# Laying out a mixer's small weights on GpSimd instead of VectorE, beside the state-space core

**Profile.** How to read it: one execution, slowest core, us unless ns; L and a number is a source line. 1 busy time by engine, 2 the same in 40 slices (tenths; PEclk the granted TensorE clock), 3 DMA queues, 4 the chain that set the end, 5 groups by cost and what they waited for, 6 DMA issues and landing times.

```text
span 2430.2 us, 33037 instructions
## 1 busy us (share of the span) xinstructions
PE 2377.9 (98%) x11655; PEld 1939.3 (80%) x11655; DVE 1469.2 (60%) x2142; ACT 1078.0 (44%) x1456; POOL 202.8 (8%) x239
## 2 busy tenths in 40 slices
PE   8999999999999999999999999999999999999999
PEld 6766888888778878888888777888888867888887
DVE  7986654532677646554226867887533686687722
ACT  5345533332555645333225644554423573454421
POOL 2010100000100011000005111000011322000000
PEclk9999999999999999999999999999999999999999
DMA  7331233333222222333334103333334302233331
GB/s 176 70 96 49 82 99 92 101 90 101 71 82 74 78 70 87 95 96 94 94 105 114 56 10 87 104 104 95 93 98 119 101 10 70 87 104 95 91 95 65
DMA packets 403511, 212.30 MB, mean 87 GB/s; under 512 B 19411, under 2 KB 398935, under 8 KB 403431
## 3 DMA queue, kind: packets, MB, share of 16 engines
q1 hardware_dynamic: 397111, 199.65, 28.6%
q0 software_dynamic: 5984, 11.53, 2.0%
q10 hardware_dynamic: 336, 0.05, 0.0%
HBM read 204.38 MB, written 4.19 MB: 86 GB/s over the span
## 4 chain that ended last, share of the span: by engine, by line
PE 84%; DVE 11%; ACT 2%; issue 1%; DVEq 1%; DMA 0%; ACTq 0%; SPq 0%
PE bank L687 69%; PE bank L733 4%; DVE tmp L1958 2%; PE bank L737 2%; DVE w_lo L1926 2%; PE bank L1316 1%; DVEq L1955 1%; DVE small L2711 1%; PE bank L763 1%; PE bank L1290 1%; PE bank L1258 1%; PE bank L1182 0%; PE bank L1128 0%; DVE tmp L1967 0%; PE bank L1219 0%
## 5 line engine op out<-in xcount | busy, mean ns | idle before, releaser
L1926 DVE TENSOR_TENSOR w_lo<-w_raw,w_hi 128x1024 fp32r<-128x1024 f32 x380 | 472.3, 1243 | 522.8 <-ACT w_hi L1390 518.2
L687 PE MATMUL bank<-h_hi,w_hi 128*128 128x512 f32 x1840 | 726.5, 395 | 2.2 <-DVEq L1955 1.2
L687 PE MATMUL bank<-h_lo,w_hi 128*128 128x512 f32 x1840 | 717.9, 390 | 0.0
L687 PE MATMUL bank<-h_hi,w_lo 128*128 128x512 f32 x1840 | 717.6, 390 | 0.0
L1390 ACT ACTIVATE w_hi<-w_raw 128x1024 fp32r<-128x1024 f32 x380 | 401.7, 1058 | 628.1 <-PE bank L687 610.7
L687 PEld LDWEIGHTS bank<-h_hi,w_hi 128*128 128x128 f32 x1840 | 346.6, 188 | 77.5 <-issue 3.8
L687 PEld LDWEIGHTS bank<-h_lo,w_hi 128*128 128x128 f32 x1840 | 346.2, 188 | 72.5
L687 PEld LDWEIGHTS bank<-h_hi,w_lo 128*128 128x128 f32 x1840 | 346.5, 188 | 72.1 <-issue 1.9
L687 PE MATMUL bank<-hid_hi,w_hi 128*128 128x512 f32 x704 | 273.9, 389 | 0.0
L687 PE MATMUL bank<-hid_hi,w_lo 128*128 128x512 f32 x704 | 273.9, 389 | 0.0
L687 PE MATMUL bank<-hid_lo,w_hi 128*128 128x512 f32 x704 | 273.9, 389 | 0.0
(11 more groups left out here) (469 smaller groups left out, 2873.6 us busy)
## 6 DMA issues: line engine op xcount, KB each, us to landing
w_raw<-in_ffn_w SPq DMA_DIRECT2D x120, 512.0 KB, 3.8
w_raw<-in_w_up SPq DMA_DIRECT2D x88, 512.0 KB, 3.8
w_raw<-in_c_w_in SPq DMA_DIRECT2D x32, 512.0 KB, 4.0
w_raw<-in_w_down SPq DMA_DIRECT2D x32, 512.0 KB, 3.6
w_raw<-in_w_in SPq DMA_DIRECT2D x28, 512.0 KB, 3.9
w_raw<-in_w_o SPq DMA_DIRECT2D x16, 512.0 KB, 3.6
w_raw<-in_ab_w_in SPq DMA_DIRECT2D x12, 512.0 KB, 6.1
w_raw<-in_ffn_w SPq DMA_DIRECT2D x16, 384.0 KB, 3.2
```

The lines of the kernel that those rows point to most:

```text
L687: mm = nc.tensor.matmul(out[:], w[:, s, k], v[:, kt], start=(kt == 0 and w is w_hi and v is hi), stop=(kt == sum(slabs) - 1 and v is lo))
L1926: nc.vector.tensor_tensor(w_lo[:, s], w_raw[:, s], w_hi[:, s].bitcast(F32), ALU.subtract).then_inc(lo_done, 1)
```

**Starting point.**

| | us |
|---|---|
| median of 3 runs | 2430.03 (2429.65 to 2431.97) |
| the profiled execution | 2432.05 |
| its span | 2430.2 |
| TensorE busy | 2377.9 (98%) |
| VectorE busy | 1469.2 (60%) |
| ScalarE busy | 1078.0 (44%) |
| GpSimd busy | 202.8 (8%) |

**Computes.**

```python
def mixer_ab(x, w_in, conv_w, conv_b, wq, wk, wv, w_if, b_if, mh_gain, skip, ...):
    proj = x @ w_in
    xm, zm, us = proj[..., :512], proj[..., 512:1024], proj[..., 1024:]
    xc = jax.nn.silu(causal_dwconv(xm, conv_w, conv_b))
    # wq, wk, wv: 128 blocks of 4 x 4, each on 4 neighbouring channels
    q, k = blocks(xc, wq), blocks(xc, wk) * (128 ** -0.5)
    v = blocks(xm, wv)
    gates = jnp.concatenate([q, k, v], axis=-1) @ w_if + b_if      # 8 columns
    h = mlstm_chunkwise(q, k, v, gates[..., :4], gates[..., 4:])
    hn = normalized(h) * mh_gain
    out_m = (hn + skip * xc) * jax.nn.silu(zm)
    y = jax.nn.gelu(s5_ssm(us, ...))                               # state-space core
    out_s = y * jax.nn.sigmoid(y @ w_glu + b_glu)
    return jnp.concatenate([out_m, out_s], axis=-1) @ w_out
```

**Change tried.** GpSimd takes over the layout, and the low halves of slabs 14 and 15. It forms the gate sums as soon as it has started the loads of the core's input; writes the gate weights when VectorE has finished the core's tables (`tables_ready`; `gate_w` lies in their scratch memory); makes the low half of slab 14 when its high half is there; and, when the high half of slab 15 is there, lays out the blocks and makes the low half of slab 15. VectorE goes from `s5_core` directly to the convolution, and waits for GpSimd's work behind it. The sums of four that were reductions on VectorE are additions on GpSimd. Two semaphores are joined in one (`first_turned`) to make room for another.

```diff
+CORE_SLAB = 14
@@ GpSimd, after the loads of u_step are started
+            def laid(ins):
+                ins.then_inc(pool_part, 1)
+                n(pool_part)
+
+            def settle():
+                pool.wait_ge(pool_part, n.now(pool_part))
+
+            def gate_sums():
+                pool.wait_ge(lstm_in, 16 * 9)
+                laid(nc.gpsimd.tensor_tensor(lstm_wif[:], lstm_w4[:].rearrange("p v k e -> p (v k) e").unsqueeze(3)
+                                             .to_broadcast([P, 12, 4, 8]), lstm_wif[:], ALU.mult))
+                laid(nc.gpsimd.tensor_tensor(value_mean, lstm_w4[:, 2, :, 0], lstm_w4[:, 2, :, 1], ALU.add))
+                settle()
+                laid(nc.gpsimd.tensor_tensor(gate_sum, lstm_wif[:, :, 0], lstm_wif[:, :, 1], ALU.add))
+                for e in (2, 3):
+                    laid(nc.gpsimd.tensor_tensor(value_mean, value_mean, lstm_w4[:, 2, :, e], ALU.add))
+                    settle()
+                    laid(nc.gpsimd.tensor_tensor(gate_sum, gate_sum, lstm_wif[:, :, e], ALU.add))
+                settle()
+                laid(nc.gpsimd.tensor_scalar(value_mean, value_mean, -1.0 / P, None, ALU.mult))
+                laid(nc.gpsimd.tensor_scalar(gate_sum[:, 4:8], gate_sum[:, 4:8], float(P) ** -0.5, None, ALU.mult))
+                settle()
+
+            def gate_weights():
+                into = gate_w[:].rearrange("p k (v g) -> p k v g", v=2)[:, :, :, 0:M_HEADS]
+                q_part, k_part, v_part = (gate_sum[:, 4 * v:4 * v + 4].rearrange("p k (v g) -> p k v g", v=2) for v in range(3))
+                pool.wait_ge(tables_ready, 1)
+                laid(nc.gpsimd.memset(gate_w[:], 0.0))
+                settle()
+                laid(nc.gpsimd.tensor_tensor(into[:, 0:4], k_part, q_part, ALU.add))
+                laid(nc.gpsimd.tensor_copy(into[:, 4:8], v_part))
+
+            def lay_out():
+                for v in (2, 0, 1):
+                    laid(nc.gpsimd.tensor_tensor(lstm_bd[:, v].rearrange("p t (n e) -> p t n e", e=4),
+                                                 lstm_w4[:, v].unsqueeze(2).to_broadcast([P, 4, 32, 4]),
+                                                 quad.unsqueeze(1).unsqueeze(3).to_broadcast([P, 4, 32, 4]), ALU.mult))
+                    if v == 2:
+                        settle()
+                        for k in range(4):
+                            laid(nc.gpsimd.tensor_scalar(lstm_bd[:, 3, k], lstm_bd[:, 2, k], value_mean[:, k:k + 1], None, ALU.add))
+                settle()
+                pool.drain().then_inc(laid_out, 1)
+
+            def low_of_slab(slab):
+                s = slab % RING
+                nc.gpsimd.tensor_tensor(w_lo[:, s], w_raw[:, s], w_hi[:, s].bitcast(F32), ALU.subtract).then_inc(lo_done, 1)
+
+            gate_sums()
+            gate_weights()
+            pool.wait_ge(hi_done, CORE_SLAB + 1)
+            low_of_slab(CORE_SLAB)
+            pool.wait_ge(hi_done, CORE_SLAB + 2)
+            lay_out()
+            low_of_slab(CORE_SLAB + 1)
+            pool.drain().then_inc(laid_out, 1)
             pool.wait_ge(ys_ready, 1)
@@ VectorE, end of s5_prepare
+                flag(tables_ready)
@@ VectorE, s5_core
                 for i in range(4):
                     turn_back(i)
-                    if i < 2:
-                        only_split(1)
-
-            def lay_out():
...
+                at["split"] += 2
+                n(hi_done, 2)
+                n(slab_done, 2)
@@ VectorE, lstm_heads
+                dve.wait_ge(laid_out, n(laid_out))
                 split()
@@ VectorE, ab
                 s5_core()
-                lay_out()
                 convolve()
+                dve.wait_ge(laid_out, n(laid_out))
                 lower_exponents()
```

More of the change, by code:

```diff
@@ L275, in program @@
         gate_sum = small[:, 152:152 + 96].rearrange("p (m g) -> p m g", m=12)
-        gate_terms = tmp[:, 0, 0:12 * 32].rearrange("p (m e g) -> p m e g", m=12, e=4)
         c_q = m("c_q", [P, SEQ], 16)
@@ L353, in program @@
             sem(k) for k in ("x_dev_ready", "x_hat_ready", "x_hat_turned", "x_raw_turned", "x_ready"))
-        s5_rows_turned = sem("s5_rows_turned")
-        gains_turned, par_turned, par_ready = sem("gains_turned"), sem("par_turned"), sem("par_ready")
+        first_turned, par_turned, par_ready = sem("first_turned"), sem("par_turned"), sem("par_ready")
         eps_ready = sem("eps_ready")
@@ L398, in program @@
         us_stored, us_loaded, us_back, ys_stored, ys_loaded = (sem(k) for k in ("us_stored", "us_loaded", "us_back", "ys_stored", "ys_loaded"))
+        tables_ready = sem("tables_ready")
         late_in, us_ready, ys_ready = sem("late_in"), sem("us_ready"), sem("ys_ready")
@@ L812, in _ @@
                     pe.wait_ge(gains_in, 16 * row_dmas[gains_in])
-                    nc.tensor.transpose(take(7)[:, 0:GAINS], rows[0:GAINS, 0], ident[0:GAINS, 0:GAINS]).then_inc(gains_turned, 1)
+                    nc.tensor.transpose(take(7)[:, 0:GAINS], rows[0:GAINS, 0], ident[0:GAINS, 0:GAINS]).then_inc(first_turned, 1)
                     for k in range(4):
@@ L854, in project @@
                 pe.wait_ge(s5_rows_in, 16 * 5)
-                nc.tensor.transpose(take(3)[:, 0:2 * GROUPS], s5_rows[:], ident[0:2 * GROUPS, 0:2 * GROUPS]).then_inc(s5_rows_turned, 1)
+                nc.tensor.transpose(take(3)[:, 0:2 * GROUPS], s5_rows[:], ident[0:2 * GROUPS, 0:2 * GROUPS]).then_inc(first_turned, 1)
                 product(h_hi, h_lo, [KD], 4)
@@ L2045, in s5_prepare @@
                 aim = par[:, ROWS["a_im"]:ROWS["a_im"] + GROUPS]
-                dve.wait_ge(s5_rows_turned, 1)
+                dve.wait_ge(first_turned, 2)
                 step(nc.vector.tensor_copy(par[:, ROWS["a_re"]:ROWS["a_re"] + 2 * GROUPS], bank[3][:, 0:2 * GROUPS]))
@@ L2916, in _ @@
                 if t == 1:
-                    dve.wait_ge(gains_turned, 1)
+                    dve.wait_ge(first_turned, 1)
                     step(nc.vector.tensor_copy(par[:, 0:GAINS], bank[7][:, 0:GAINS]))
```

**Outcome.** Run time stayed within half a per cent, up by 0.23%.

| | before | after |
|---|---|---|
| median, us | 2430.96 (14 runs, 2429.57 to 2432.43) | 2435.83 (14 runs) |
| profiled execution, us | 2432.05 | 2436.42 |
| its span, us | 2430.2 | 2434.6 |
| TensorE busy, us | 2377.9 | 2379.8 |
| VectorE busy, us | 1469.2 | 1469.2 |

The ratio is 1.0023, with a 95% interval of 1.0015 to 1.0030: slower by 4.9 us between the medians (3.6 to 7.3 by the interval). The before runs of this table include those made beside the new kernel.

The account below looks back on a forecast made before the run. The prediction took VectorE as the bound up to the first exit product, then TensorE until 138.7 us. Overlap of +4.4 us less a 1.5 us wait gave +2.9 us: 2432.5 us, range 2428.6 to 2437.

Parts of the forecast that it names:

- The gain has a ceiling of 1.5 us, the wait behind the convolution: First layer, before the last gate products: only TensorE's 1.46 us wait for the late convolution closes, gaining at most 1.5 us.
- GpSimd beside VectorE delays the first exit product, and all behind it: Before 124.3 us: GpSimd work overlapping VectorE makes the exit products 4.4 us later, and all that follows shifts by that.
- 0.6 us lost per us of overlap, on two thirds of 11 us: 4.4 us: Before 124.3 us: 11 us of GpSimd work slows VectorE's instructions reading two SBUF operands, about two thirds of its work there.
- The sum, +2.9 us, and 2432.5 us: Whole kernel: +4.4 us of delay less 1.5 us of closed wait gives +2.9 us, predicted as 2432.5 us.
- within 0.2% (77%): Whole kernel: the time stays within 0.2% of the kernel before, given a 77% chance.
- the side that had 19%: Whole kernel: slower than the kernel before by over 0.2%, given a 19% chance.
- A longer TensorE wait near 122 us could cost clock: TensorE's wait near 122 us: if longer, it could also cost clock; this was the tail, with no separate size.

**Why the prediction was right, and where its size was off.**

The main cause of the slower time, shown: GpSimd's instructions that read two tensors from SBUF (its multiplications and subtractions, not its additions of a column value) stop VectorE's instructions with two SBUF inputs until they end, and in the change such stops lie in four places on the way to the state-space core's first exit product. They add 4.9 of the 5.85 us by which that product starts later; 0.09 us were lost beside the additions of a column value, 0.28 us are a new drain and trifles, and 0.57 us lie ahead of all new work and come and go between traces. With every one of GpSimd's arithmetic instructions replaced by writes, and all order and waits kept, the kernel took 2429.88 us instead of 2435.83, and the product started at 124.29 us as in the kernel before (124.32).

- *The gain has a ceiling of 1.5 us, the wait behind the convolution.* Right. The wait of 1.46 us before the last gate products is gone, and the projections are 1.66 us less late than the exit products (4.19 against 5.85). With only writes on GpSimd the whole gain was 1.2 us in the median, not clear of noise, and the projections started 1.70 us earlier than before. Taking 7.5 us from VectorE could not bring more, since TensorE is bound by its own exit products for the 14.4 us in which they run.
- *GpSimd beside VectorE delays the first exit product, and all behind it.* Right in kind. Putting all but the gate sums after the first part of rotating back, with all work still on GpSimd, moved the product from 130.17 to 126.39 us.
- *0.6 us lost per us of overlap, on two thirds of 11 us: 4.4 us.* This is the term whose model was wrong. The row that it rested on (a subtraction of 1.47 us where 1.22 is usual, beside 0.39 us of GpSimd) reads as a slowdown by 0.6, but fits a full stop as well: GpSimd ended at 244.71 and the subtraction at 245.79, 1.08 us later, and in the change's trace a VectorE instruction of the same size also ended 1.08 us after the GpSimd instruction that had stopped it. The change shows the full stop: one 64-column scan of 2.37 us instead of 0.26. Nor does all of GpSimd's busy time count. Its four additions of a column value, 3.05 us in the profile, cost the scans beside them 0.09 us (1.66 against 1.57), and what VectorE reads from PSUM went on at 0.68 us. The traces give 1.66 (gate sums) + 2.07 (low half of slab 14) + 0.58 and 0.60 (block expansions) + 0.09 (column additions) = 5.0 us of stops, and 0.28 us for the new drain and trifles. That 4.4 came so near to 5.0 is in part luck: GpSimd was busy for 14.5 us ahead of the first exit product, not 11, and lost VectorE 5.0 / 14.5 = 0.35 us per us of it, not 0.6 x 2/3 = 0.4; a rate for each us is not what the stops follow.
- *The sum, +2.9 us, and 2432.5 us.* Measured +4.9 (3.6 to 7.3): 2435.83 us lies inside the stated range of 2428.6 to 2437, 3.3 us above the forecast. Of the three outcomes the most likely one by the forecast, within 0.2% (77%), was missed by a little: the ratio is 1.0023, on the side that had 19%, with an interval (1.0015 to 1.0030) that reaches over the border. The stops and the drain less the returned wait give 5.0 + 0.3 - 1.7 = 3.6 us, the lower end of the measured interval. In the profiled pair the rest can be followed: the 0.57 us from ahead of all new work make it 4.2 at the projections; a fall of the clock that only the old kernel's trace has (0.72 granted from 196 to 202 us) takes 1.6 off, and one that only the new kernel's has (0.57 from 888 to 892 us) puts 1.7 on, which gives the 4.4 us between the spans. Such falls lay elsewhere in other traces, and the change does not act there. What makes up the rest of the 4.9 us between the medians stays open.
- *A longer TensorE wait near 122 us could cost clock.* It did not there: TensorE waited 1.99 us up to 127.27, and the clock granted from 126 to 130 us was 1.00. The clock fell behind another wait that the forecast did not name, 2.17 us up to 109.95, with 0.62 of full speed granted between 111 and 114 us. TensorE's exchange of the sums behind it came 4.1 us late, but it still had to wait 1.99 us for VectorE, so that fall has no price. When all but the gate sums started later, TensorE waited 1.74 us at the same place and the clock stayed at 1.00. With the low halves back on VectorE it fell there too (0.61), and the first exit product was 2.7 us late, which the stops left in that kernel explain.

**What to carry to other kernels.**

Work handed from VectorE to GpSimd is not off VectorE's path while both have instructions that read two tensors from SBUF: every microsecond of such a GpSimd instruction can come back as a standstill, and the worst case seen is a long one beside a chain of short VectorE ones (2.61 us against scans of 0.26). Before moving such work, see which engine is the bound in that stretch and for how long; here VectorE was bound until 124 us and TensorE for the next 14 us, and the work stood in the first stretch. What went on beside each other at the usual times here: VectorE's instructions with two SBUF inputs beside GpSimd's writes (scans of 1.56 us beside memsets) and beside its additions of a column value, and VectorE's products with an operand in PSUM beside any of it (0.68 us). The exception is VectorE's multiplication by a column, SBUF to SBUF: a pair of them took 1.68 us beside a GpSimd memset and 2.97 us beside a GpSimd subtraction, where 1.00 is usual.

**What was not expected.**

A full standstill, where the trace of before read as a slowdown; and it goes both ways: GpSimd's multiplication of 384 columns in the gate sums took 0.89 us in one trace and 1.82 us in another, beside the same VectorE instruction. In the first of these the VectorE instruction is recorded as starting 0.51 us ahead of GpSimd's (79.14 against 79.65) and was stopped even so, so the recorded starts do not tell which of the two will wait.

The exit products can fall to the lower clock as a whole. In the profiled run of the kernel with the low halves back on VectorE, TensorE was busy for all of 132 to 150 us at a granted clock of 0.52 of 2.4 GHz, near the lower level of 1.2 GHz, after a wait of 0.58 us at 131. Four of its ten runs took some 10 us more than the other six, at a mean clock of 0.990 against 0.995; of the change one run in fourteen (2447.32 us, 0.990) looks like it; of the kernel before none of the 27 beside them. Only one such run was traced, so that the others lost it in the same place is argued and not shown.
